# Banded attention on pairs of heads, with the scores as two products of 128 rows instead of three of 64

**Profiler page.** One profiled execution on the slowest core, in us unless ns is written; L12 is line 12 of the kernel. 1 busy time (PEld: TensorE's weight loads), 2 busy tenths in 40 slices (PEclk: granted clock), 3 DMA queues, 4 the chain that ended last, 5 costly groups with the idle time before them and its releaser, 6 DMA issues.

```text
span 2393.1 us, 26176 instructions
## 1 busy us (share of the span) xinstructions
PE 2241.9 (94%) x10494; PEld 1862.8 (78%) x10494; DVE 1559.8 (65%) x1995; ACT 1005.6 (42%) x1205; POOL 43.4 (2%) x86
## 2 busy tenths in 40 slices
PE   6999899889999999999998998799899989978997
PEld 6988688677878888887887887578788778867885
DVE  3455756678888777657776767755667665466444
ACT  4444544443343344344344334444444444434442
POOL 0000001000000000000000000000000000000000
PEclk9999799989999999999999999855799999989998
DMA  7364254557776777757785874400287655534551
GB/s 271 122 212 172 79 176 153 184 175 239 257 251 231 254 260 266 246 163 239 267 264 174 274 254 147 172 1 1 91 287 256 229 163 189 184 106 141 193 187 42
DMA packets 295767, 452.97 MB, mean 189 GB/s; under 512 B 12608, under 2 KB 191040, under 8 KB 295648
## 3 DMA queue, kind: packets, MB, share of 16 engines
q1 hardware_dynamic: 289360, 434.68, 54.0%
q0 software_dynamic: 5600, 14.48, 2.0%
q10 hardware_dynamic: 688, 2.16, 0.2%
HBM read 450.22 MB, written 1.05 MB: 189 GB/s over the span
## 4 chain that ended last, share of the span: by engine, by line
PE 76%; DVE 13%; ACT 4%; DMA 4%; issue 2%; SPq 0%; ACTq 0%; DVEq 0%
PE bank L1613 33%; PE bank L1640 16%; PE bank L412 12%; PE bank L468 5%; DMA b<-in_mod_w 4%; DVE lo L254 3%; PE bank L731 2%; DVE b L1450 2%; PE bank L1624 1%; PE bank L531 1%; ACT hi L245 1%; PE bank L771 1%; PE bank L322 1%; DVE bn L1028 1%; PE bank L772 1%
## 5 line engine op out<-in xcount | busy, mean ns | idle before, releaser
L254 DVE TENSOR_TENSOR lo<-raw,hi 128x2048 fp32r<-128x2048 f32 x342 | 779.2, 2285 | 370.6 <-ACT hi L245 367.7
L245 ACT ACTIVATE hi<-raw 128x2048 fp32r<-128x2048 f32 x342 | 651.0, 1909 | 367.6 <-PE bank L1640 251.4
L1613 PE MATMUL bank<-hi,xt_hi 128*128 128x512 f32 x1392 | 558.1, 401 | 10.4 <-DVE xt_lo L374 7.6
L1613 PE MATMUL bank<-hi,xt_lo 128*128 128x512 f32 x1392 | 547.6, 393 | 0.0
L1613 PE MATMUL bank<-lo,xt_hi 128*128 128x512 f32 x1392 | 547.1, 393 | 0.0
L1613 PEld LDWEIGHTS bank<-hi,xt_hi 128*128 128x128 f32 x1392 | 265.0, 190 | 65.1 <-issue 10.0
L1613 PEld LDWEIGHTS bank<-hi,xt_lo 128*128 128x128 f32 x1392 | 264.3, 190 | 57.4
L1613 PEld LDWEIGHTS bank<-lo,xt_hi 128*128 128x128 f32 x1392 | 265.2, 191 | 53.4 <-issue 0.5
L1640 PE MATMUL bank<-hi,ht_hi 128*128 128x512 f32 x696 | 222.6, 395 | 6.8 <-DVE ht_lo L1691 6.8
L1640 PE MATMUL bank<-lo,ht_hi 128*128 128x512 f32 x696 | 219.8, 392 | 0.0
L1640 PE MATMUL bank<-hi,ht_lo 128*128 128x512 f32 x696 | 219.2, 391 | 0.0
(11 more groups left out here) (291 smaller groups left out, 2579.5 us busy)
## 6 DMA issues: line engine op xcount, KB each, us to landing
raw<-in_ffn_wi SPq DMA_DIRECT2D x220, 512.0 KB, 4.9
b<-in_mod_w SPq DMA_DIRECT2D x144, 512.0 KB, 5.9
raw<-in_w SPq DMA_DIRECT2D x128, 512.0 KB, 4.5
raw<-in_ffn_wo SPq DMA_DIRECT2D x55, 1024.0 KB, 4.9
raw<-in_w_in SPq DMA_DIRECT2D x40, 1024.0 KB, 5.3
raw<-in_w SPq DMA_DIRECT2D x32, 1024.0 KB, 5.0
raw<-in_w_branch SPq DMA_DIRECT2D x12, 1024.0 KB, 5.1
raw<-in_w_mem_kv SPq DMA_DIRECT2D x8, 1024.0 KB, 7.5
```

What stands on the lines that cost most here:

```text
L245: s.then_inc(s.e.activation(self.m["hi"][:, n % SPLIT_SLOTS, 0:used], self.m["raw"][:, n % RAW_SLOTS, 0:used], ACT.Copy), "act_hi", ("hi", n))
L254: s.then_inc(s.e.tensor_tensor(self.m["lo"][:, n % SPLIT_SLOTS, 0:used], self.m["raw"][:, n % RAW_SLOTS, 0:used], self.m["hi"][:, n % SPLI ...
L1613: last = s.e.matmul(ps[:], a[:, kk, tok], b[:, j, :], start=(kk == 0 and p == 0), stop=(kk == KD - 1 and p == 2))
```

**Starting point.**

- profiled execution: 2396.4 us, span 2393.1 us
- PE busy: 2241.9 us (94%), 10494 matmuls
- VectorE busy: 1559.8 us (65%)
- ScalarE busy: 1005.6 us (42%)
- GpSimd busy: 43.4 us (2%), 86 instructions, nearly all of them issues of transfers
- mean granted TensorE clock: 0.938
- the chain that ended last: PE 76%, VectorE 13%, ScalarE 4%, DMA 4%
- PE's score line L731 in that chain: 2% of the span

**Task.**

```python
def window_sink_attention(h, hc, w_qkv, b_qkv, w_o, sink, cos, sin, ctx_queries):
    scale = HEAD_DIM ** -0.5
    q, k, v = jnp.split(h @ w_qkv + b_qkv, [Q_WIDTH, Q_WIDTH + KV_WIDTH], axis=-1)
    q = apply_axial_rope(q.reshape(B_, S_, N_HEADS, HEAD_DIM) * scale, cos, sin)
    ...
    rel = jnp.arange(BLOCK)[:, None] - jnp.arange(SPAN)[None, :] + WINDOW
    band = jnp.abs(rel) <= WINDOW
    ...
    # per block of 128 queries: scores against the banded keys and the context keys,
    # one softmax over both and the sink, then the weighted sum of the values, then w_o
```

**Change tried.** A unit is now a pair of heads and a block of queries: 16 units instead of 32. The keys lie twice on the rows already (rows 0 to 63 and 64 to 127 hold the same keys). The new stage `StackQueries` writes the hi half of a head's queries on one half of the rows and the lo half on the other, so that one product of 128 rows with the keys' hi gives (hi+lo)·hi, and a second one with the keys' lo gives the rest: two products for a head instead of three. The softmax sum now scales the weights before they are transposed, on GpSimd, in SBUF. The values lie twice side by side (`DoubleValues`) and are the stationary operand; the transposed weights of both heads are streamed, 256 columns in one product, twelve products for a pair. Their output has features on the rows, so that the stage writes hi and lo of `mix0`'s operand itself, and `yt` is gone. The masks, maxima and sums of two heads are single VectorE instructions. The transposes are as before: eight 128x128 blocks for a pair. The eight PSUM banks are given by number: four for scores, two for transposes, two for results.

```diff
-class WindowHeads(Heads):
...
-    def score(self, s, u):
-        h, t = self.units[u]
-        rows, both = slice((h % 2) * HEAD_DIM, (h % 2 + 1) * HEAD_DIM), self.k.ps(self.scores[u][0][0])[:]
-        both = both.rearrange("p (c s) -> p c s", c=2)
-        for i, (x, w) in enumerate(((0, 0), (0, 1), (1, 0))):
-            last = s.e.matmul(both, self.q[x][rows, h // 2, t * P:t * P + P], self.keys[rows, :, w, h // GROUP, :],
-                              start=(i == 0), stop=(i == 2))
-        return last
...
+class WindowPairs(Stage):
+
+
+
+
+    def __init__(self, k, name, q, keys, v, ready, free):
+        super().__init__(k, name)
+        self.q, self.keys, self.v, self.ready, self.free = q, keys, v, ready, free
+        out = q.rearrange("p (k two) s -> p k two s", two=2)
+        self.dst = (out[:, :, 0, :], out[:, :, 1, :])
+        self.units = [(j, t) for j in range(N_HEADS // 2) for t in range(NT)]
+        self.n = len(self.units)
+
+    def half(self, jj):
+        pairs = [2 * j + t for j in (2 * jj, 2 * jj + 1) for t in range(NT)]
+        return [(self.name, what, p) for p in pairs for what in ("out_hi", "out_lo")]
+
+    def plan(self, s):
+        self.scores, self.turns, self.mixes = {}, {}, {}
+        for i in range(-2, self.n + 1):
+            if i + 2 < self.n:
+                self.scores[i + 2] = [self.k.take_bank(2 * (i % 2) + c) for c in range(2)]
+            if 0 <= i < self.n:
+                self.turns[i] = [self.k.take_bank(4 + c) for c in range(2)]
+            if 0 <= i - 1 < self.n:
+                self.mixes[i - 1] = self.k.take_bank(6 + i % 2)
+        yield
+
+    def soft(self, p, c):
+        return self.m["work"][:, 2 * (p % 2) + c, :]
+
+    def pe(self, s):
         s.wait_ge(*self.ready)
+        for i in range(-2, self.n + 1):
+            if i + 2 < self.n:
+                self.score(s, i + 2)
+            if 0 <= i < self.n:
+                for c in range(2):
+                    use = self.turns[i][c]
+                    s.wait_ge((self.name, "scaled", i, c), self.k.empty(use))
+                    for b in range(4):
+                        cols = slice(b * P, b * P + P)
+                        last = s.e.transpose(self.k.ps(use[0])[:, cols], self.soft(i, c)[:, cols], self.m["ident"][:])
+                    s.then_inc(last, "pe_attn", (self.name, "turned", i, c))
+            if 0 <= i - 1 < self.n:
+                self.mix(s, i - 1)
+        s.mark((self.name, "pe"))
+        yield
+
+    def score(self, s, p):
+        j, t = self.units[p]
+        for c, use in enumerate(self.scores[p]):
+            s.wait_ge(self.k.empty(use))
+            for w in range(2):
+                last = s.e.matmul(self.k.ps(use[0]).rearrange("p (c s) -> p c s", c=2),
+                                  self.q[:, 2 * j + c, t * P:t * P + P], self.keys[:, :, w, 2 * j // GROUP, :],
+                                  start=(w == 0), stop=(w == 1))
+        s.then_inc(last, "pe_attn", (self.name, "scored", p))
+
+    def mix(self, s, p):
+        j, t = self.units[p]
+        g, use = 2 * j // GROUP, self.mixes[p]
+        hi, lo = self.m["at_hi"][:, p % 2], self.m["at_lo"][:, p % 2]
+        s.wait_ge((self.name, "lo", p, 1), self.k.empty(use))
+        for b in range(4):
+            vh, vl = [v[:, b // 2, b % 2, g, :, :] for v in self.v]
+            for i, (v, a) in enumerate(((vh, hi), (vl, hi), (vh, lo))):
+                last = s.e.matmul(self.k.ps(use[0])[:, 0:2 * P], v, a[:, b, :, :], start=(b == 0 and i == 0),
+                                  stop=(b == 3 and i == 2))
+        s.then_inc(last, "pe_attn", (self.name, "mixed", p))
+
+    def act(self, s):
+        for i in range(-2, self.n + 1):
+            if 0 <= i + 1 < self.n:
+                self.exponents(s, i + 1)
+            if 0 <= i < self.n:
+                for c, use in enumerate(self.turns[i]):
+                    s.wait_ge((self.name, "turned", i, c), (self.name, "mixed", i - 2), *self.free)
+                    s.then_inc(s.e.activation(self.m["at_hi"][:, i % 2, :, c, :],
+                                              self.k.ps(use[0]).rearrange("p (b q) -> p b q", b=4), ACT.Copy),
+                               "act_out", (self.name, "hi", i, c))
+            if 0 <= i - 1 < self.n:
+                j, t = self.units[i - 1]
+                s.wait_ge((self.name, "mixed", i - 1))
+                for c in range(2):
+                    rows = slice(c * HEAD_DIM, (c + 1) * HEAD_DIM)
+                    s.then_inc(s.e.activation(self.dst[0][rows, j, t * P:t * P + P],
+                                              self.k.ps(self.mixes[i - 1][0])[rows, c * P:c * P + P], ACT.Copy),
+                               "act_out", (self.name, "out_hi", i - 1))
+        s.mark((self.name, "act"))
+        yield
+
+    def exponents(self, s, p):
+        st = self.m["st"][:, p % 4, :]
+        s.wait_ge((self.name, "bias", p), *self.free)
+        for c, use in enumerate(self.scores[p]):
+            s.wait_ge((self.name, "turned", p - 2, c))
+            s.then_inc(s.e.activation(self.soft(p, c), self.k.ps(use[0]), ACT.Exp, bias=st[:, 2 + c:3 + c],
+                                      accum_out=st[:, 6 + c:7 + c]), "act_out", ("bank", *use))
+        s.then_inc(s.e.activation(st[:, 8:10], st[:, 4:6], ACT.Exp), "act_out", (self.name, "exp", p))
+
+    def dve(self, s):
+        for i in range(-2, self.n + 1):
+            if i + 2 < self.n:
+                self.soften(s, i + 2)
+            if 0 <= i + 1 < self.n:
+                st = self.m["st"][:, (i + 1) % 4, :]
+                s.wait_ge((self.name, "exp", i + 1))
+                s.then_inc(s.e.tensor_tensor(st[:, 10:12], st[:, 6:8], st[:, 8:10], ALU.add), "dve_out")
+                s.wait_prev()
+                s.then_inc(s.e.reciprocal(st[:, 12:14], st[:, 10:12]), "dve_out", (self.name, "scale", i + 1))
+            if 0 <= i < self.n:
+                for c, use in enumerate(self.turns[i]):
+                    hi = self.m["at_hi"][:, i % 2, :, c, :]
+                    s.wait_ge((self.name, "hi", i, c), (self.name, "mixed", i - 2), *self.free)
+                    s.then_inc(s.e.tensor_tensor(self.m["at_lo"][:, i % 2, :, c, :],
+                                                 self.k.ps(use[0]).rearrange("p (b q) -> p b q", b=4),
+                                                 hi.bitcast(F32), ALU.subtract), "dve_out",
+                               (self.name, "lo", i, c), ("bank", *use))
+            if 0 <= i - 1 < self.n:
+                (j, t), use = self.units[i - 1], self.mixes[i - 1]
+                s.wait_ge((self.name, "out_hi", i - 1))
+                for c in range(2):
+                    rows, tok = slice(c * HEAD_DIM, (c + 1) * HEAD_DIM), slice(t * P, t * P + P)
+                    s.then_inc(s.e.tensor_tensor(self.dst[1][rows, j, tok], self.k.ps(use[0])[rows, c * P:c * P + P],
+                                                 self.dst[0][rows, j, tok].bitcast(F32), ALU.subtract), "dve_out",
+                               (self.name, "out_lo", i - 1), ("bank", *use))
+        s.mark((self.name, "dve"))
+        yield
+
+    def soften(self, s, p):
+        j, t = self.units[p]
+        st, first = self.m["st"][:, p % 4, :], self.scores[p][0][0]
+        other, sinks = slice(P, 2 * P) if t == 0 else slice(0, P), self.m["sinks"]
+        both = self.m["banks"][:, first:first + 2, :]
+        s.wait_ge((self.name, "scored", p), ("ld", "tables"))
+        s.then_inc(s.e.tensor_tensor(both[:, :, other], both[:, :, other],
+                                     self.m["window"][:, t, :].unsqueeze(1).to_broadcast([P, 2, P]), ALU.add), "dve_out")
         s.wait_prev()
+        s.wait_ge((self.name, "scaled", p - 4, 1), *self.free)
+        s.then_inc(s.e.tensor_reduce(st[:, 0:2], both, AX.X, ALU.max, negate=True), "dve_out")
         s.wait_prev()
         s.wait_ge("sinks")
+        s.then_inc(s.e.tensor_tensor(st[:, 2:4], st[:, 0:2], sinks[:, 1, 2 * j:2 * j + 2], ALU.min), "dve_out")
         s.wait_prev()
+        s.then_inc(s.e.tensor_tensor(st[:, 4:6], sinks[:, 0, 2 * j:2 * j + 2], st[:, 2:4], ALU.add), "dve_out",
+                   (self.name, "bias", p))
+
+    def pool(self, s):
+        for p in range(self.n):
+            st = self.m["st"][:, p % 4, :]
+            s.wait_ge((self.name, "scale", p))
+            for c in range(2):
+                s.then_inc(s.e.tensor_scalar(self.soft(p, c), self.soft(p, c), st[:, 12 + c:13 + c], None, ALU.mult),
+                           "pool_out", (self.name, "scaled", p, c))
+        yield
...
-    def mix(self, s, u):
-        g = self.units[u][0] // GROUP
-        out, n = self.k.ps(self.mixes[u][0])[:, 0:2 * HEAD_DIM], HEAD_DIM
-        hi, lo = self.m["at_hi"][:, u % 2, :], self.m["at_lo"][:, u % 2, :]
-        blocks = [self.v[:, source, :, b, g * n:(g + 1) * n] for source in range(2) for b in range(NT)]
-        for b, v in enumerate(blocks):
```

(157 more changed lines are left out.)

**Outcome.** Change in run time: -2.5%.

The changed kernel takes 2335.38 us (median of 2332.7 to 2339.64), 59.6 us less than the kernel before beside it (2394.95 us). The ratio is 0.9753, with a 95% interval of 0.9734 to 0.9773.

What follows compares the result with a forecast made beforehand. TensorE at clock 0.50 was taken as the stage's bound, giving 2380 to 2392 us if the clock stayed; likelier it rises and VectorE bounds, saving 45 to 53 us, counted as 37. Predicted 2358 us, range 2338 to 2389.

Steps and rivals of the forecast that it cites:

- scores that fill all 128 rows: Windowed attention: clock stayed 0.50 with half the rows filled, 0.98 in the product behind; the change brings the stage nearer that.
- the discount on the risen clock: Windowed attention: of 45 to 53 us less at full clock, only 37 us counted, since the clock may fall again.
- the likelier case: Windowed attention: clock rises for much of the stage, VectorE becomes the bound, sixteen pairs take 80 to 88 us.
- A second term: A pair at full clock: VectorE's splits, maximum, mask and small operations, with waits about 5 to 5.5 us.
- Two prices for the low clock: Stage at clock 0.50: twelve 256-column value products at 0.31 to 0.35 us each; 512 columns at full clock 0.26 us.
- the small terms: Around the stage: transposing and splitting behind it gone, 4.7 us; more query and value splits ahead, about 3 us.
- The strongest risk named: Stage's scaling on GpSimd: over 4.2 us for 512 columns means over 8.4 us a pair, kernel near 2405 us.

**Why the direction was right and the size too small.**

**The main cause.** The gain comes from the TensorE clock of one stage, the windowed attention, together with an order of work in which ScalarE no longer waits, in every unit, for the maximum that VectorE has just found. Before, TensorE worked without a gap in the stage, but at a granted clock of 0.50 (1.2 GHz), and set the pace with 4.17 us for a head and block, 8.34 us for two heads. After, the clock is 1.00 (2.4 GHz) in the middle of the stage, and two heads take 4.49 us. The stage with the transposes behind it fell from 138.0 to 79.8 us, 58.2 of the 61.4 us by which the spans differ.

**What lifted the clock.** The forecast put it down to scores that fill all 128 rows. That is enough, but not the only thing that is enough. These kernels show it, each with its clock from 1570 to 1610 us and over its whole stage:

| structure | score products | products with the values | clock, middle | clock, whole stage | time |
|---|---|---|---|---|---|
| heads singly (before) | 3 of 64 rows | 128 and 64 columns | 0.50 | 0.50 | 2395 us |
| heads singly | 3 of 128 rows | 128 and 64 columns | 0.96 | 0.84 | 2377.5 us |
| heads singly, exponential one step later | 3 of 128 rows | 128 and 64 columns | 1.00 | 0.95 | 2335.0 us |
| pairs | 3 of 64 rows | 128 and 64 columns | 0.50 | 0.50 | 2389.6 us |
| pairs | 3 of 64 rows | 256 columns | 0.96 | 0.88 | 2340.4 us |
| pairs | 2 of 64 rows | 256 columns | 0.87 | 0.84 | 2343.9 us |
| pairs | 2 of 128 rows | 128 and 64 columns | 0.96 | 0.83 | 2345.1 us |
| pairs (the change) | 2 of 128 rows | 256 columns | 1.00 | 0.91 | 2335.4 us |

The clock stays at 0.50 only where both kinds of product are in their old form, and this in both structures. In those two kernels TensorE was busy for all 40 of 40 us, so it isn't gaps that held the clock down. The Trainium skill, "TensorE: Matmul & The Clock Gate", section "Part 1: The HAM clock gate", says that the gate follows how busy the engine has recently been, with the low level for an idle engine. If busy means having instructions in flight, this case's rows say otherwise: 40.00 of 40 us busy at 0.50, and 32.08 of 40 us busy at 1.00 in the changed kernel. How the chip weighs rows against columns stays open; the runs show which forms rise, not a law.

**The step that failed: the discount on the risen clock.** The prediction named the risen clock as the likelier case, with 45 to 53 us saved in the stage, but then counted on 37 us because the clock might fall again in between. Without the transposes behind it the stage fell from 133.3 to 79.8 us, by 53.5 us, just above the top of that sum. The clock did fall again, for a short time near the stage's end, and was 0.91 over the whole of it, but it held 1.00 through the middle 40 us. The discount was worked out from no row, and at about 12 us (49 - 37) it is more than half of the 22.6 us by which the time was missed.

**A second term was mis-sized, and another was missing.** A pair at full clock was taken as 5 to 5.5 us, and it measured 4.49 us in the middle of the stage. The error lies in VectorE's work, put at some 4.8 us a pair: it was busy for 35.49 of 40 us, or 4.0 us a pair, since the mask, the small operations and the last split came to 1.65 us instead of 2.2 us and instructions overlap at their ends. The waits left were 0.5 us a pair, within what the estimate allowed. At 4.49 us sixteen pairs would take 72 us, 12 us less than the middle of the estimate; but the stage's start and end, which the sum didn't have, took the other 8 us of the 79.8. So the two together make only some 4 us of the miss. That the stage came out so near to the sum was thus partly luck: two errors went against each other.

**The rest of the miss, some 6 us, lies outside the stage.** In the two profiled executions `mix0`'s first 72 products took 16.36 us after and 18.59 us before, when they began at the low clock. And all that precedes the last copy of the keys ended 5.4 us earlier (1538.58 instead of 1544.02 us). The change doesn't touch that stretch, and among the traces of kernels that are the same up to there it differs by as much: 1545.8 and 1539.7 us in two kernels with single heads. So no gain of the change is shown there.

**Two prices for the low clock were too high, without effect on the result.** The twelve products of 256 columns with the values were put at 0.31 to 0.35 us each, 3.7 to 4.2 us a pair, "about as much" as before. But before, these products took 1.55 us a unit (1598.29 to 1599.84 us in the chain), 3.1 us for two heads; and where the changed kernel ran at the low clock, near the stage's end, the twelve took 2.57 us, 0.21 us each. The price of 512 columns at full clock, 0.26 us, was taken from products that began at the low clock; in the changed kernel, at 1.00 from the start, it was 16.36 / 72 = 0.23 us.

**What was right: the small terms.** The transposing and splitting behind the stage (4.7 us) is gone, and the splits of queries and values ahead of it have grown. From the last copy of the keys to the first score it took 1548.36 - 1544.02 = 4.3 us before, and 1547.01 - 1538.58 = 8.4 us now, so 4.1 us more where 3 were forecast. The two nearly cancel. With the pairs and everything else of the change in place, but both kinds of product in their old form, the kernel took 2389.6 us, 2.3 us less than the kernel before beside it. All that the change does apart from the form of its products is worth that little as long as the clock is low.

**Why the clock alone isn't the gain either.** The kernel before with nothing changed but 128 rows in its score products had a clock of 0.96 in the middle of the stage and took 2377.5 us, 15 us less than before and not 60. The next bound was a ring of waits: in every unit VectorE's lo, mask and maximum and then ScalarE's exponential and hi, one after the other, 3.58 us. The changed kernel has the exponential one step behind the maximum. With that one step added to the single heads and 128 rows, a unit fell to 2.24 us and the kernel to 2335.0 us, the change's own time. So of the 59.6 us, about 15 come with full rows alone, and the other 45 or so only when this ring is opened as well; neither the work saved by pairs, nor GpSimd, nor two score products instead of three is needed for them. The two causes aren't wholly separate: with the ring closed TensorE was busy for only 27.77 of the middle 40 us, and its clock over the whole stage was 0.84; with the ring opened it was 0.95. Whether the later exponential would gain anything at the low clock wasn't tried; TensorE worked without a gap there, at 4.17 us a unit, so nothing is to be expected of it.

**The other side: GpSimd.** The strongest risk named was that GpSimd takes over 4.2 us for 512 columns. It took 1.56 us. It is busy for 27.94 of 40 us, so it doesn't set the pace by its own work. But its 3.12 us for two of them stand in every turn of the chain, 8.98 us for two pairs, so a faster scaling might still shorten a pair; that wasn't tried. VectorE's 4.0 us of work in a pair of 4.49 us would leave at most 0.5 us a pair, some 8 us in all, as an estimate. The Trainium skill, "GPSIMD Engine Reference", section "3.1 Elementwise — side-by-side cycle accounting", gives 769 ns for 512 elements as the best case of a tight loop; the measured scaling of 128x512 took twice that, and the measurement decides.

**What to carry to other kernels.**

Read the granted clock of each stage before counting products: a stage where TensorE is busy without a gap at 0.50 may be worth more than all the work that can be cut from it. Here fuller products lifted it, either all rows in the scores or 256 columns for a loaded operand. Then ask what bounds the stage at full clock, and look there for engines that wait for each other in turn within one step. Undo the parts one by one and also together: each of two edits undone alone left the clock high here, and only both undone showed what they did.

**What the runs showed of the hardware that had not been expected.**

- TensorE can be busy for 135 of 138 us and stay at a granted clock of 0.50 throughout, as in the stage before the change. In the single heads with full rows in the score products and the exponential one step later, it was busy for all of the middle 40 us at 1.00.
- At the low clock twelve products of 256 columns took 2.57 us, 0.21 us each or 0.84 ns a column. Three score products of 512 columns came to 1.57 us in the chain, six in a row (pairs with both kinds of product in their old form) to 2.86 us: the three further ones cost 0.43 us each, also 0.84 ns a column. Of the 1.57 us for three in a row, some 0.3 us therefore isn't columns. What it is was not tried.
